# Lending the block columns' memory to the weight loads as a raw slot, with two neighbouring changes of placement

## What was changed

The tiles blk (the block products' columns) and probs move so that each lies under one slot of raw_last; blk's slot is lent once the fourth block product is done, that of probs once the sixth tile is turned. The transposed compressed probabilities, which lay in blk, move to idx_w. The slot table is computed anew: every free slot carries the place in the stream at which it is taken to come free, and each piece takes the slot with the lowest. raw_early takes loads up to piece gate 4 instead of out 12. The norm rows leave raw_early's memory for memory behind raw_last, and are loaded once the mix is complete; the clearing of hidden waits for raw_early's last piece.

```diff
@@ -134,35 +134,36 @@
 RAW_LAST = RAW_LATE + LATE_SLOTS
 RAW_SPARE = RAW_LAST + LAST_SLOTS
 N_SLOTS = RAW_SPARE + 2
-EARLY_END = AT["out", 12]
+EARLY_END = AT["gate", 4]
 SPARE_END = AT["gate", 0]
-AHEAD = RAW_SLOTS + 1 + SPLIT_SLOTS + 1
-GROWTH = [(AT["pw", 0], RAW_LATE, ("window", 0)), (AT["out", 0], RAW_LATE + 4, ("window", 0)),
-          (AT["out", 2], RAW_LATE + 1, ("window", 1)), (AT["out", 3], RAW_LATE + 5, ("window", 1)),
-          (AT["out", 6], RAW_LATE + 2, ("window", 2)), (AT["out", 7], RAW_SPARE, ("window", 2)),
-          (AT["out", 10], RAW_LATE + 3, ("window", 3)), (AT["out", 11], RAW_SPARE + 1, ("window", 3)),
-          (AT["gate", 2], RAW_LAST, ("keys", None)),
-          (AT["up", 2], RAW_LAST + 1, ("values", None)), (AT["up", 3], RAW_LAST + 2, ("values", None)),
-          (AT["gate", 4], RAW_LAST + 3, ("mixing", None)), (AT["gate", 5], RAW_LAST + 4, ("mixing", None))]
-
-
+
+
+def freed(n):
+
+    return n + {("cmp", 0): 0.5, ("cmp", 1): 1.5, ("cmp", 2): 2, ("cmp", 3): 2.7, ("pw", 0): 1.5}.get(STREAM[n], 0)
+
+
+GROWTH = [(AT["dq", 0] + 0.5, RAW_LATE, ("window", 0)), (AT["dq", 0] + 0.6, RAW_LATE + 4, ("window", 0)),
+          (AT["v", 2] + 0.5, RAW_LATE + 1, ("window", 1)), (AT["v", 2] + 0.6, RAW_LATE + 5, ("window", 1)),
+          (AT["v", 3] + 0.5, RAW_LATE + 2, ("window", 2)), (AT["v", 3] + 0.6, RAW_SPARE, ("window", 2)),
+          (AT["dq", 3] + 0.5, RAW_LATE + 3, ("window", 3)), (AT["dq", 3] + 0.6, RAW_SPARE + 1, ("window", 3)),
+          (AT["out", 4] + 0.5, RAW_LAST, ("keys", None)),
+          (AT["keys", 3] + 0.5, RAW_LAST + 3, ("blocks", None)), (AT["out", 8] + 0.5, RAW_LAST + 4, ("probabilities", None)),
+          (AT["out", 9] + 0.7, RAW_LAST + 1, ("values", None)), (AT["out", 9] + 0.8, RAW_LAST + 2, ("values", None))]
 SLOT, BEFORE, USE = [], [], []
-_free, _last, _uses = list(range(RAW_SLOTS + 1)), {}, {}
+_free, _last, _uses = [(s - 99, s) for s in range(RAW_SLOTS + 1)] + [(key, s) for key, s, _ in GROWTH], {}, {}
+_last.update((s, what) for _, s, what in GROWTH)
 for _n in range(len(STREAM)):
-    for _at, _s, _what in GROWTH:
-        if _n == _at:
-            _last[_s] = _what
-            _free.insert(0, _s)
-    while (_n >= EARLY_END and _free[0] == RAW_EARLY) or (_n >= SPARE_END and _free[0] in (RAW_SPARE, RAW_SPARE + 1)):
+    _free.sort()
+    while (_n >= EARLY_END and _free[0][1] == RAW_EARLY) or (_n >= SPARE_END and _free[0][1] in (RAW_SPARE, RAW_SPARE + 1)):
         _free.pop(0)
-    _s = _free.pop(1 if ("cmp", _n) in [(STREAM[_m][0], _m + RAW_SLOTS + 1) for _m in (_last.get(_free[0]),)
-                                    if isinstance(_m, int)] else 0)
+    _s = _free.pop(0)[1]
     SLOT.append(_s)
     BEFORE.append(_last.get(_s))
     _uses[_s] = _uses.get(_s, 0) + 1
     USE.append(_uses[_s])
     _last[_s] = _n
-    _free.append(_s)
+    _free.append((freed(_n), _s))
 LAST_EARLY = max(n for n in range(len(STREAM)) if SLOT[n] == RAW_EARLY)
 LAST_SPARE = max(n for n in range(len(STREAM)) if SLOT[n] == RAW_SPARE)
 
@@ -224,8 +225,7 @@
             raw_early = sb("raw_early", [P, PIECE], F32, mixed)
 
         hidden = sb("hidden", [P, 8, 5 * OWN], F32R)
-        norm_rows = sb("norm_rows", [8, HALF])
-        sb("hidden_end", [P, 2 * PIECE - 8 * 5 * OWN - HALF])
+        sb("hidden_end", [P, 2 * PIECE - 8 * 5 * OWN])
 
         window = ExitStack()
         with window:
@@ -273,6 +273,8 @@
                 taps = sb("taps", [P, TAP_TOKS, CONV_WIDTH], F32, tapping)
             pT = sbm("pT", [P, 2, SEQ])
             q_rows = sbm("q_rows", [P, 2, SEQ])
+            blk = sbm("blk", [P, 2, CMP_BLOCK * CMP_BLOCK])
+            probs = sbm("probs", [P, 4, SEQ])
             params = sbm("params", [P, S_WIDTH])
             indexing = ExitStack()
             with indexing:
@@ -292,9 +294,7 @@
             iwg = sbm("iwg", [P, W_IKWG])
             idx_scale = sbm("idx_scale", [P, IDX_PAIRS])
             gates = sbm("gates", [P, PAIRS, 3])
-            probs = sbm("probs", [P, 4, SEQ])
             qT = sbm("qT", [P, 2, HEADS * OWN])
-            blk = sbm("blk", [P, 2, CMP_BLOCK * CMP_BLOCK])
             ones = sbm("ones", [P, P])
             neg_slope = sbm("neg_slope", [P, 2 * PAIRS])
         feed = ctx.enter_context(ExitStack())
@@ -307,6 +307,7 @@
         spread = sb("spread", [P, 1], F32, feed)
         std = sb("std", [P, 1], F32, feed)
         rstd = sb("rstd", [P, 1], F32, feed)
+        norm_rows = sb("norm_rows", [8, HALF], F32, feed)
 
         dist = table[:, T_DIST:T_DIST + SEQ]
         fold = table[:, T_FOLD:T_FOLD + P]
@@ -319,7 +320,7 @@
         w2 = params[:, S_W2:S_W2 + 2 * P].rearrange("p (a d) -> p a d", a=2)
         pool_w = params[:, S_POOL:S_POOL + 4 * P].rearrange("p (g d) -> p g d", g=4)
         relu = probs
-        cmp_pT = blk[:, 0, 0:PAIRS * P].rearrange("p (j r) -> p j r", j=PAIRS)
+        cmp_pT = idx_w[:, 0:PAIRS, :]
         iqT = qT[:, :, :].rearrange("p q t -> p (q t)")
         hid = gate_act
 
@@ -482,6 +483,10 @@
                     there, piece = before
                     if there == "window":
                         used(sp, "v", piece)
+                    elif there == "blocks":
+                        sp.wait_ge(cmp_used, 4)
+                    elif there == "probabilities":
+                        sp.wait_ge(turned, N_TILES)
                     elif there == "keys":
                         sp.wait_ge(scored, N_TILES)
                     elif there == "values":
@@ -534,15 +539,15 @@
 
             low_through(AT["v", 3])
 
-            low_ready(pool, LAST_EARLY)
-            nc.gpsimd.dma_start(norm_rows[:, :], norms).then_inc(norms_loaded, 16)
             low_ready(pool, LAST_SPARE)
             nc.gpsimd.dma_start(acc[:, :], x_own).then_inc(x_own_loaded, 16)
             pool.wait_ge(mix_lo, KT)
+            nc.gpsimd.dma_start(norm_rows[:, :], norms).then_inc(norms_loaded, 16)
             nc.gpsimd.tensor_copy(pick[0:8, :, :].rearrange("r i (h t) -> r (i h) t", h=2),
                                   ident[0:8, 0:8].unsqueeze(2).to_broadcast([8, 8, OWN])).then_inc(pick_ready, 1)
             low_through(AT["gate", 1])
             used(pool, "out", KT - 1)
+            low_ready(pool, LAST_EARLY)
             nc.gpsimd.memset(hidden[:, :, :].bitcast(F32).rearrange("p k (c t) -> p k c t", t=OWN)[:, :, 0:5:2, :], 0.0)\
                 .then_inc(zeros_ready, 1)
```

## The program it belongs to

```python
(u_pool, c_a, c_g, d_q, d_k, d_v, i_q, i_k, i_w,
 n_q, n_ck, n_cv, n_sk, n_sv, n_wk, n_wv, n_g) = jnp.split(x @ w_in[l], IN_OFFSETS, axis=-1)
...
y_nsa = _nsa_attention(...)     # among others: blocks of 32 tokens through cmp_k_w1, cmp_v_w1
mix = jnp.concatenate([y_pool, y_conv, y_dsa, y_nsa], axis=-1)
x = _layernorm(DN_ALPHA * x + mix @ w_out[l], ln1_g[l], ln1_b[l])
gate, up = jnp.split(x @ w_gate_up[l], 2, axis=-1)
x = _layernorm(DN_ALPHA * x + (jax.nn.silu(gate) * up) @ w_down[l], ln2_g[l], ln2_b[l])
```

## Where the time went without the edit

| | |
|---|---|
| time, median of 3 runs | 647.35 us (646.39 to 647.8) |
| the profiled execution | 645.91 us, span of its slowest core 644.1 us |
| spans of the 8 cores | 636.5 to 644.1 us |
| granted clock, by core | 0.979 to 0.988 |
| PE, DVE, ACT, POOL busy | 577.8, 500.0, 408.1, 32.0 us |
| read from memory | 200.65 MB, 312 GB/s over the span |
| weight queue | 92.2% of 16 engines' span |
| chain that ended last | PE 45%, DMA 29%, DVE 16%, ACT 7% |

### Profiler output for the unedited kernel

One profiled execution on the slowest core, in us unless ns is written; L12 is line 12 of the kernel. 1 busy time (PEld: TensorE's weight loads), 2 busy tenths in 40 slices (PEclk: granted clock), 3 DMA queues, 4 the chain that ended last, 5 costly groups with the idle time before them and its releaser, 6 DMA issues.

```text
span 644.1 us, 6720 instructions; the slowest of 8 cores (636.5 to 644.1 us)
## 1 busy us (share of the span) xinstructions
PE 577.8 (90%) x2686; PEld 440.0 (68%) x2686; DVE 500.0 (78%) x407; ACT 408.1 (63%) x339; POOL 32.0 (5%) x27
## 2 busy tenths in 40 slices
PE   7899999999999998969999999997787878788794
PEld 6677776789997864747676777775655756565573
DVE  2676679879368796879797989897877778787795
ACT  3565654254369884768687887866666666666671
POOL 0000000024500003000000000000000000000000
PEclk8999999999999997999999999999999999999998
DMA  8999998785999999999999999999999999999970
GB/s 211 305 328 310 323 312 286 247 253 196 314 343 347 342 303 335 345 345 349 320 326 351 340 348 340 311 342 347 343 345 336 329 342 340 336 342 335 342 275 34
DMA packets 29663, 201.61 MB, mean 313 GB/s; under 512 B 3320, under 2 KB 3320, under 8 KB 7104
## 3 DMA queue, kind: packets, MB, share of 16 engines
q1 hardware_dynamic: 29232, 199.41, 92.2%
q0 software_dynamic: 400, 1.78, 0.8%
HBM read 200.65 MB, written 0.52 MB: 312 GB/s over the span
## 4 chain that ended last, share of the span: by engine, by line
PE 45%; DMA 29%; DVE 16%; ACT 7%; issue 1%; SPq 0%; DVEq 0%; ACTq 0%
DVE w_lo L466 15%; DMA raw<-in_weights 13%; DMA raw_last<-in_weights 11%; ACT w_hi L1048 6%; DMA raw_late<-in_weights 5%; PE psum L643 3%; PE psum L600 3%; PE psum L645 3%; PE psum L644 3%; PE psum L601 3%; PE psum L563 3%; PE psum L565 3%; PE psum L564 3%; PE psum L663 2%; PE psum L665 2%; PE psum L664 2%
## 5 line engine op out<-in xcount | busy, mean ns | idle before, releaser
L600 PE MATMUL psum<-w_hi,own 128*128 128x512 f32 x400 | 167.8, 419 | 41.0 <-DVE w_lo L466 39.3
L1048 ACT CAST w_hi<-raw 128x2048 fp32r<-128x2048 f32 (+3 forms) x69 | 126.4, 1839 | 85.7 <-DMA raw<-in_weights 32.9
L466 DVE TENSOR_TENSOR w_lo<-raw,w_hi 128x2048 fp32r<-128x2048 f32 (+3 forms) x64 | 142.0, 2223 | 38.0 <-ACT w_hi L1048 37.9
L601 PE MATMUL psum<-w_lo,own 128*128 128x512 f32 x400 | 158.8, 397 | 0.0
L466 DVE TENSOR_TENSOR w_lo<-raw_late,w_hi 128x2048 fp32r<-128x2048 f32 x58 | 131.9, 2289 | 26.4 <-ACT w_hi L1048 26.2
L1048 ACT CAST w_hi<-raw_late 128x2048 fp32r<-128x2048 f32 x58 | 110.2, 1908 | 44.3 <-DMA raw_late<-in_weights 27.6
L600 PEld LDWEIGHTS psum<-w_hi,own 128*128 128x128 f32 x400 | 76.1, 190 | 84.0 <-DVE w_lo L466 52.5
L466 DVE TENSOR_TENSOR w_lo<-raw_last,w_hi 128x2048 fp32r<-128x2048 f32 x43 | 97.9, 2289 | 20.2 <-ACT w_hi L1048 20.2
L1048 ACT CAST w_hi<-raw_last 128x2048 fp32r<-128x2048 f32 x43 | 81.5, 1908 | 30.1 <-DMA raw_last<-in_weights 23.0
L601 PEld LDWEIGHTS psum<-w_lo,own 128*128 128x128 f32 x400 | 76.4, 191 | 14.4 <-issue 0.5
L643 PE MATMUL psum<-w_hi,hidden 128*128 128x512 f32 x176 | 71.1, 404 | 6.4 <-DVE w_lo L466 6.2
(11 more groups left out here) (214 smaller groups left out, 695.1 us busy)
## 6 DMA issues: line engine op xcount, KB each, us to landing
raw<-in_weights SPq DMA_DIRECT2D x66, 1024.0 KB, 14.0
raw_late<-in_weights SPq DMA_DIRECT2D x60, 1024.0 KB, 27.5
raw_last<-in_weights SPq DMA_DIRECT2D x45, 1024.0 KB, 31.9
raw_early<-in_weights SPq DMA_DIRECT2D x5, 768.0 KB, 8.0
raw<-in_x SPq DMA_DIRECT2D x6, 512.0 KB, 8.9
raw_early<-in_weights SPq DMA_DIRECT2D x3, 1024.0 KB, 8.7
raw<-in_weights SPq DMA_DIRECT2D x3, 768.0 KB, 8.8
raw_spare<-in_weights SPq DMA_DIRECT2D x2, 1024.0 KB, 14.1
```

Source lines behind the costliest of these rows:

```text
L466: engine.tensor_tensor(lo, raw_of(n), hi.bitcast(F32), ALU.subtract).then_inc(done, 1)
L600: nc.tensor.matmul(psum[:, bank, :], own[:, k, :], hi[:, cols], start=k == 0, stop=False)
L601: mm = nc.tensor.matmul(psum[:, bank, :], own[:, k, :], lo[:, cols], start=False, stop=k == last_k)
L1048: nc.scalar.copy(parts_of(at)[0], raw_of(at)).then_inc(hi_done, 1)
```

## Expected

The prediction took the end to be set by when the 200 MB of loads are in. It summed 3.06 us for the block columns' slot and 0.7 us for the second dip to about 3.7 us less: 643.6 us, range 641.5 to 646.8.

## Timing with the edit

The edit saved 0.54% of the run time.

The changed kernel takes 644.55 us (median of 6 executions, 643.63 to 645.04) where the kernel before takes 647.58 us on the same chip; the ratio is 0.9946, 95% interval 0.9927 to 0.9965, or 2.3 to 4.7 us less of 647 us. Timed once more on another chip it takes 641.63 us beside 645.76 us, ratio 0.9927, interval 0.9900 to 0.9954.

What follows compares the result with a forecast made beforehand.

Steps and rivals of the forecast that it cites:

- One more slot moves one more megabyte before the window opens: Before 156.63 us: block columns' memory as sixth slot from about 132 us, one megabyte more at 343 GB/s, 3.06 us.
- The second dip: Loads at 225 to 233 us, share 0.88, about 1.0 us idle: slots lent earlier fill most, counted as 0.7 us.
- The norm rows cost nothing: Norm rows asked for at about 225 us instead of 214 us have until the fold at 244 us; cost zero.
- The way to the other side: Load queue: a lent slot free late holds up all behind, some 7 us, 650 us; slower by over 0.2%: chance 0.10.
- Every idle microsecond filled is a microsecond at the end: Loads before the saturated stretch: each microsecond of idle DMA filled takes one microsecond off the end.

## Looking back

### Why the prediction was nearly right

The kernel gained because 1.0 MB more of weights cross before 161 us, while TensorE is busy without a pause and the loads would have idled, and another 0.5 MB by 241 us. Of the 4.3 us by which the mean span fell in the second timing, 1.4 come from the new order of the slots and 2.9 from the block columns' slot, about half of these only because raw_early, keys and probabilities are lent to the loads for longer. The forecast was 3.7 us less, 643.6 us, made of 3.06 us for the block columns' slot and 0.7 us for a second dip. Measured were 644.55 us, and by the ratio 3.5 us less (2.3 to 4.7). That the sum came so near is in part luck: the new order of the slots, which the forecast priced at nothing, gave twice what its second term was to give.

*One more slot moves one more megabyte before the window opens, worth 3.06 us.* Right in mechanism, and in size with a condition. By 161 us 46.42 MB are in where 45.41 were before, over all cores. Lending the slot only much later, with all else of the change kept, left a mean span 1.4 us below the kernel before instead of 4.3, so the slot is worth 2.9 us. Where raw_early is withdrawn as early as before and keys and probabilities are lent late, the same slot is worth only 1.5 us (± 0.4, the mean spans of two kernels on one chip). Taking a slot away in the same stretch cost 1.14 MB and 3.5 us.

*The second dip, 225 to 233 us, is filled by the fifth early slot and by the earlier memory of keys and probabilities, 0.7 us.* This step failed, in cause and size. On the mean of the cores the dip begins at 217 us. With all of that taken back and the block slot too, it was filled all the same (share 1.000 from 225 to 233 us, 0.931 before), and the mean span was 1.4 us below the kernel before, twice the 0.7; with the later lending put back it was 1.4 us again. The new slot table does it: in the kernel that keeps only the table, raw_early holds out 9 instead of out 5 when it is withdrawn, so gate 3 and up 0 leave 3.8 and 6.7 us earlier. (In the changed kernel it is withdrawn later and holds out 14.) The bytes agree: this kernel stands level with the one before at 161 us (45.38 and 45.41 MB), has moved as much from there to 217 us (18.77 and 18.75), and is 0.6 MB ahead at 241 us, 1.8 us at 340 GB/s. That placement by itself was not isolated: the one run that tried, a single slot swapped in the kernel before, filled this dip but stopped the queue elsewhere. Nor is the table parted from the moved tiles and the later load of the norm rows, which the kernel with the table alone has too.

*What the later lending is for* the forecast had not seen. Without the block slot it is worth nothing (1.4 us with and without it). With it, the whole change is at 4.3 us and the block slot without the later lending at 2.9: raw_early holds pw there, an early piece, when it is withdrawn, the loads idle from 209 to 225 us (shares of 0.95 and 0.97 on its slowest core), and part of the lead is lost. So in the changed kernel the later lending does keep the loads busy, but against a gap that the block slot brings with it, and not against the dip of the kernel before. The two figures were timed on different chips, each against the kernel before on its own, with errors of 0.3 and 0.4 us.

*The norm rows cost nothing.* Right. They are asked for at 225.3 us and land 10.1 us later, by 235.4 us; TensorE reads them at 247.3 us. The trace of the changed kernel:

```profile
L830 PE MATMUL psum<-norm_rows,pick x16: 587/587/1217, 247.3 to 343.9; 8*128 8x512 f32 x16
L545 POOL DMA_DIRECT2D norm_rows<-in_norms x1: 516/516/516, 225.3 to 225.3; - x1
...
DMA to landing us min/median/max: 10.1/10.1/10.1
```

*The way to the other side,* one lent slot that comes free late and holds up all behind it, did not come true in the change, since its table uses each lent slot only behind what frees it. It came true in the kernel before with output piece 5 moved to a slot that came free late: 10 us between two issues, 1.7 MB lost, 3.2 us on the mean span and a time of 650.13 us.

*Every idle microsecond filled is a microsecond at the end* held for the change by its time, and less well by its bytes. The changed kernel is 1.5 MB ahead at 241 us, which would be 4.4 us; 4.3 (± 0.3) were measured on the mean span. Yet its trace moves only 331 GB/s from 241 to 300 us where the kernel before moves 343, and 332 in its second trace, so that 0.8 and 1.0 MB of the lead are left at 300 us. The loads of core 3 issued in that stretch land after 9.8 us (median) instead of 13.1, the other cores alike; first the changed kernel, then the kernel before:

```profile
DMA to landing us min/median/max: 6.0/9.8/18.1
```

```profile
DMA to landing us min/median/max: 11.1/13.1/23.2
```

So fewer loads are queued, but that alone does not explain the rate: the kernel with the block slot and without the later lending has medians of 9.5 to 12.2 us by core, close to those of the changed kernel (9.0 to 11.7), and moves 341 GB/s; the one with the later lending and no block slot has 11.5 to 13.9 us and moves 336. The 343 of the kernel before is also the highest of all traces; the new table alone shows 338. Why the changed kernel moves less there stays open, and so does whether any of the lead is lost by it. In the kernel with output piece 5 moved, the step held only in part: 1.7 MB lost by 241 us would be 5.0 us, and 3.2 were measured.

### What to carry to other kernels

Where transfers set the end, count the bytes that are in by the end of each stretch in which compute is the limit: a slot more in such a stretch is worth its bytes divided by the saturated rate, as long as no later stretch runs out of slots and gives the lead back. With one queue in order, a slot is worth what its last holder's place allows: give each piece the slot that comes free first, and when a slot has to be withdrawn, let it hold the latest piece (the runs agree with this, though none shows it by itself). A test that moves one slot moves the place of all behind it too, so read the whole table before trusting it.

### What the runs showed of the hardware

A busy share near 1 is not a fixed rate. From 241 to 300 us the changed kernel moves 331 GB/s at a share of 0.995 and the kernel before 343 at 0.999, means over the cores. Within the kernel before it is 313 at 0.995 from 161 to 177 us and 343 at 0.999 from 177 to 193 us.

Where the loads are partly idle, a busy microsecond moved more in one stretch: from 145 to 153 us the changed kernel moves 251 GB/s at a share of 0.67 on the mean of the cores, or 374 GB/s of busy time, beside 342 at 0.994 to 0.996 from 217 to 233 us. The two stretches behind it do not show this: 238 at 0.73 and 303 at 0.89 from 153 to 161 us are 328 and 340 GB/s of busy time. The Trainium skill, in HBM Reference, "Specifications (TRN2)", has a core alone at about 425 GB/s and says that the two cores of a pair share their bandwidth. The first of these stretches agrees with that and the other two do not bear it out; no run here stopped one core.
